# The last outputs of a_out and a_gate, and the first of the next linear, in two token halves

## The edit

The last three output tiles (units 5, 6 and 7) of a_out and of a_gate are made in two halves of 256 tokens: all three tiles for the first half of the tokens, then all three for the second. The norm behind them is made for each half by itself: squares, sums, root, spread, update of x, high and low moving parts. The next linear (a_ffn_in, a_in1 or b_pre_in0) makes its first four output tiles in two halves as well. The two halves of an output tile lie in different banks, the spread of the second half in the bank that held the sums. The diff, cut to its core:

```diff
-BACK_A = (2, 3, 0, 1, 4, 5, 6, 7)
+BACK_A = (2, 3, 0, 1, 4, 5, 6, 7, 2, 3, 4)
 A_TILES = tuple(range(9)) + (11, 12, 13, 14, 15, 16, 17, 9, 10)
+HALF = (slice(0, S // 2), slice(S // 2, S))
+SPLIT_FROM = 5
...
+        SPLIT_POST = [f"{n}{l}" for l in range(LAYERS) for n in ("a_out", "a_ple")]
+        SPLIT_PRE = ["a_ffn_in0", "a_in1", "a_ffn_in1", "b_pre_in0"]
...
+            def second_half(name, following):
+
+                u0, post = lin[following].u0, SPLIT_FROM
+                add_squares(name, post - 1, post + 2)
+                root(name, 0)
+                splits(u0 + 2)
+                add_squares(name, post + 3, post + 4)
+                splits(u0 + 3)
+                add_squares(name, post + 4, post + 5)
+                splits(u0 + 4)
+                add_squares(following, 0, 4)
+                root(name, 1)
+                add_squares(following, 4, 16)
+                root(following)
 
             def up_to(name):
...
+            def second_half(L, taken, following, gain):
+
+                i = SPLIT_FROM
+                taken(i + 3)
+                after_unit(L, 0, i)
+                taken(i + 4)
+                move(following, gain, 0)
+                after_unit(L, 0, i + 1)
+                square_x(following, 0)
+                move(following, gain, 1)
+                square_x(following, 1)
+                taken(i + 5)
+                after_unit(L, 0, i + 2)
+                for i in range(2, 16):
+                    move(following, gain, i)
+                    square_x(following, i)
 
...
+                    def scaled_to_bank(k):
+                        out, rstd = banks[6 + k % 2][:, at], banks[STAT if half else BCAST][:, at]
+                        if gain is None:
+                            last = nc.vector.tensor_tensor(out, y[:, k, at], rstd, ALU.mult)
+                        else:
+                            last = nc.vector.scalar_tensor_tensor(out=out, in0=y[:, k, at], scalar=col(gain, k),
+                                                                  in1=rstd, op0=ALU.mult, op1=ALU.mult)
+                        last.then_inc(dve_chain, 1)
+                        chain.n += 1
...
+                for half in range(2):
+                    spread_ready(norm, half)
+                    for k in range(KT + 1):
+                        if k < KT:
+                            update(k, half)
+                            if half == 0:
+                                beside(k)
+                        if k:
+                            low(k - 1, half)
+                        if half == 0 and k == 5:
+                            variance(norm, 1)
...
-            def three(bank, slot, tile, k, first, last):
+            def three(bank, slot, tile, k, first, last, half=None):
 
                 hi, lo = w_hi[:, slot, tile * P:(tile + 1) * P], w_lo[:, slot, tile * P:(tile + 1) * P]
-                nc.tensor.matmul(bank[:, :], hi, mvh[:, k, :], start=first, stop=False)
-                nc.tensor.matmul(bank[:, :], hi, mvl[:, k, :], start=False, stop=False)
-                return nc.tensor.matmul(bank[:, :], lo, mvh[:, k, :], start=False, stop=last)
+                at = part(half)
+                nc.tensor.matmul(bank[:, at], hi, mvh[:, k, at], start=first, stop=False)
+                nc.tensor.matmul(bank[:, at], hi, mvl[:, k, at], start=False, stop=False)
+                return nc.tensor.matmul(bank[:, at], lo, mvh[:, k, at], start=False, stop=last)
...
+            def halves(norm, product):
+
+                for half in range(2):
+                    for i in range(SPLIT_FROM, KT):
+                        for k in range(KT):
+                            last = product(i, k, half)
+                            if half and i == SPLIT_FROM + 1 and k == 4:
+                                spread(norm, 0)
+                        last.then_inc(unit_done if half else half_done, 1)
+                        if half and i == SPLIT_FROM:
+                            if norm.startswith("a_out"):
+                                pe.wait_ge(y_scaled, 11 * int(norm[-1]) + BACK_A.index(BCAST) + 1)
+                            sum_squares(norm, 0)
...
+                if name in SPLIT_PRE:
+                    half = 0
+                    for k in range(KT):
+                        pe.wait_ge(mv_lo, m0 + k + 1)
+                        for j in range(min(k, RING)):
+                            of_x(j, k)
+                        if k < RING:
+                            pe.wait_ge(w_lo_ready, L.u0 + k + 1)
+                            if after.startswith("a_ple"):
+                                pe.wait_ge(bank_free, L.e0 - 2 + min(k, 2))
+                            else:
+                                pe.wait_ge(y_scaled, 11 * int(after[-1]) + 9 + min(k, 2))
+                            for i in range(k + 1):
+                                of_x(k, i)
+                        if k == 3:
+                            sum_squares(after, 1)
+                        if k == 5:
+                            spread(after, 1)
+                    half, m0 = 1, m0 + KT
...
-                for i in range(RING, KT):
-                    partial(l, i, 0, KT)
+                partial(l, RING, 0, KT)
+                out = lin[f"a_out{l}"]
+
+                def product(i, k, half):
+                    if k == 0 and half == 0:
+                        pe.wait_ge(w_lo_ready, out.u0 + i + 1)
+                    n = i + 3 * half
+                    if k == 0 and half:
+                        pe.wait_ge(y_scaled, 11 * l + BACK_A.index(BACK_A[n]) + 1)
+                    return three(banks[BACK_A[n]], (out.u0 + i) % RING, k, k, k == 0, k == KT - 1, half)
+
+                halves(f"a_out{l}", product)
+
...
+            def gate_units(l):
+
+                L = lin[f"a_gate{l}"]
+
+                def product(i, k, half):
+                    if k == 0 and half == 0:
+                        pe.wait_ge(w_lo_ready, L.u0 + i + 1)
+                    n = i + 3 * half
+                    if k == 0:
+                        pe.wait_ge(bank_free, L.e0 + n - 3)
+                    return three(banks[LIN[n % 4]], (L.u0 + i) % RING, k, k, k == 0, k == KT - 1, half)
+
+                halves(f"a_ple{l}", product)
...
-                from_x(f"a_in{l}", lambda s: values_beside(l, s), 9)
+                from_x(f"a_in{l}", lambda s: values_beside(l, s), 9, "a_ple0" if l else None)
                 for n in range(SLOTS):
                     attention_slot(l, n)
                 attention_tail(l)
-                pe.wait_ge(y_scaled, 8 * l + BACK_A.index(STAT) + 1)
-                sum_squares(f"a_out{l}")
-                pe.wait_ge(y_scaled, 8 * l + BACK_A.index(BCAST) + 1)
-                spread(f"a_out{l}")
-                from_x(f"a_ffn_in{l}")
+                from_x(f"a_ffn_in{l}", after=f"a_out{l}")
                 down(f"a_ffn_out{l}")
 
                 for n in range(3):
...
-                from_x(f"a_gate{l}")
-                sum_squares(f"a_ple{l}")
-                spread(f"a_ple{l}")
+                from_x(f"a_gate{l}", units=SPLIT_FROM)
+                gate_units(l)
```

More of the change, by code:

```diff
@@ L448, in program, with part, blocks, used @@
             DIRECT.update({f"a_out{l}": KT - 1, f"a_ffn_out{l}": KT - 1, f"a_ple{l}": KT - 1})
-        SUMS, n_sums = {}, 0
+        SPLIT_POST = [f"{n}{l}" for l in range(LAYERS) for n in ("a_out", "a_ple")]
+        SPLIT_PRE = ["a_ffn_in0", "a_in1", "a_ffn_in1", "b_pre_in0"]
+        SQUARES, SQ, USED, STEP, SUMS, n_sq, n_used, n_step, n_sums = {}, {}, {}, {}, {}, 0, 0, 0, 0
         for n in NORM:
[L451 to L455, removed]
+            if n in SPLIT_POST:
+                parts = [(k, None) for k in range(SPLIT_FROM)] + [(k, h) for h in (0, 1) for k in range(SPLIT_FROM, KT)]
+            elif n in SPLIT_PRE:
+                parts = [(k, h) for h in (0, 1) for k in range(KT)]
+            else:
+                parts = [(k, None) for k in range(KT)]
+            SQUARES[n], SQ[n], USED[n], STEP[n], SUMS[n] = parts, n_sq, n_used, n_step, n_sums
+            n_sq += len(parts)
+            n_used += len(parts) - (2 if n in SPLIT_POST else 0)
+            n_step += 2 if n in SPLIT_POST else 1
+            n_sums += 2 if n in SPLIT_POST else n not in DIRECT
+        def part(half):
+            return slice(0, S) if half is None else HALF[half]
+        def blocks(half):
+            return range(TB) if half is None else range(2 * half, 2 * half + 2)
+        def used(name, i):
+            return USED[name] + i - (name in SPLIT_POST and i > KT - 1)
+        def sq_at(name, i):
+            k, half = SQUARES[name][i]
+            return sq[:, k % 4, part(half)]
+        def last_square(name, half):
+            return SQUARES[name].index((KT - 1, half))
+        GATE_ITEMS = SQUARES["a_ple0"]
+        def half_before(l, name):
+            return 6 * l + (3 if name == "a_gate" else 0)
+        XR, n_xr = {}, 0
```

(151 more changed lines are left out.)

147 lines of the change are left out of this document (84 added, 63 removed).

## The computation

```python
for l in range(DEPTH):
    h = rmsnorm(x, g_pre_mix[l])
    proj = h @ w_in[l]
    ...
    y = jnp.concatenate([y_a, y_b, y_c], axis=-1) @ w_out[l]
    x = x + rmsnorm(y, g_post_mix[l])
    h = rmsnorm(x, g_pre_ffn[l])
    gate, up = jnp.split(h @ w_ffn_in[l], 2, axis=-1)
    f = (jax.nn.silu(gate) * up) @ w_ffn_out[l]
    x = x + rmsnorm(f, g_post_ffn[l])
    e = p[l] @ w_ple_up[l]
    g = jax.nn.sigmoid(rmsnorm(x, g_ple_gate[l]) @ w_ple_gate[l])
    x = x + rmsnorm(e * g, g_ple_post[l])
```

## Where the time went without the edit

| what | value |
|---|---|
| median of 3 executions | 3431.64 us (3429.42 to 3431.77) |
| the profiled execution, its span | 3430.29 us, 3428.5 us |
| mean granted TensorE clock | 0.979 of full speed |
| TensorE matmul, busy | 3315.9 us, 97% of the span, 15424 instructions |
| GpSimd, VectorE, ScalarE, busy | 1642.0, 1177.2, 1158.4 us |
| TensorE busy / granted clock, 248 to 264 us (a_out0 to a_ffn_in0) | 9.65 of 16.00 us / 0.78 |
| the same, 694 to 712 us (a_gate0 to a_in1) | 7.29 of 18.00 us / 0.60 |
| the same, 948 to 964 us (a_out1 to a_ffn_in1) | 9.64 of 16.00 us / 0.78 |
| the same, 1395 to 1413 us (a_gate1 to b_pre_in0) | 7.55 of 18.00 us / 0.56 |

### Its profile

How to read it: one execution, slowest core, us unless ns; L and a number is a source line. 1 busy time by engine, 2 the same in 40 slices (tenths; PEclk the granted TensorE clock), 3 DMA queues, 4 the chain that set the end, 5 groups by cost and what they waited for, 6 DMA issues and landing times.

```text
span 3428.5 us, 42580 instructions
## 1 busy us (share of the span) xinstructions
PE 3315.9 (97%) x15424; PEld 2710.7 (79%) x15424; DVE 1177.2 (34%) x1770; ACT 1158.4 (34%) x1760; POOL 1642.0 (48%) x854
## 2 busy tenths in 40 slices
PE   8999999989999999899999999999999999799998
PEld 6777888777778887788888778888888888578887
DVE  4533124445331144411445232124312432421133
ACT  4743222438432233422333432222322233232222
POOL 6735444657254445644456334444544453154443
PEclk9999999989999999899999999999999999899998
DMA  4112222121122222322222122222222222022221
GB/s 150 44 54 88 96 98 98 68 97 42 45 91 97 93 98 74 108 98 92 97 88 91 56 68 92 93 97 98 94 98 98 97 94 74 31 80 98 98 98 55
DMA packets 80217, 293.78 MB, mean 86 GB/s; under 512 B 8907, under 2 KB 9291, under 8 KB 79852
## 3 DMA queue, kind: packets, MB, share of 16 engines
q1 hardware_dynamic: 78768, 286.06, 24.2%
q10 hardware_dynamic: 1340, 6.23, 0.5%
HBM read 290.15 MB, written 2.10 MB: 85 GB/s over the span
## 4 chain that ended last, share of the span: by engine, by line
PE 87%; POOL 4%; issue 3%; DVE 3%; ACT 1%; DMA 0%; POOLq 0%; SPq 0%; DVEq 0%; ACTq 0%
PE bank L1721 27%; PE bank L1722 27%; PE bank L1723 27%; POOL diag L628 1%; POOL w_lo L517 1%; PE bank L2093 1%; POOL scr L563 1%; PE bank L1766 1%; PE bank L2054 1%; PE bank L1748 1%; PE bank L2074 1%; PE bank L1919 0%; DVE mvl L1127 0%; PE bank L2289 0%; PE bank L1897 0%
## 5 line engine op out<-in xcount | busy, mean ns | idle before, releaser
L517 POOL TENSOR_TENSOR w_lo<-w_raw,w_hi 128x1024 fp32r<-128x1024 f32 x537 | 1313.5, 2449 | 1553.5 <-ACT w_hi L696 1553.1
L1721 PE MATMUL bank<-mvh,w_hi 128*128 128x512 f32 x4296 | 1704.8, 397 | 50.2 <-DVE mvl L1127 43.7
L1722 PE MATMUL bank<-mvl,w_hi 128*128 128x512 f32 x4296 | 1682.8, 392 | 0.0
L1723 PE MATMUL bank<-mvh,w_lo 128*128 128x512 f32 x4296 | 1682.4, 392 | 0.0
L696 ACT ACTIVATE w_hi<-w_raw 128x1024 fp32r<-128x1024 f32 x537 | 568.1, 1060 | 1832.6 <-PE bank L1723 1829.4
L1721 PEld LDWEIGHTS bank<-mvh,w_hi 128*128 128x128 f32 x4296 | 813.2, 189 | 245.1 <-DVE mvl L1127 42.6
L1723 PEld LDWEIGHTS bank<-mvh,w_lo 128*128 128x128 f32 x4296 | 813.0, 189 | 172.2
L1722 PEld LDWEIGHTS bank<-mvl,w_hi 128*128 128x128 f32 x4296 | 814.0, 189 | 162.8 <-issue 0.2
L1199 DVE TENSOR_TENSOR scr<-bank,rstd_b 128x512 f32<-128x512 f32 x264 | 181.3, 691 | 995.0 <-PE bank L1723 994.8
L1216 DVE TENSOR_TENSOR mvl<-big,mvh 128x512 fp32r<-128x512 f32 x132 | 270.0, 2056 | 346.6 <-ACT mvh L770 346.6
L628 POOL TENSOR_TENSOR diag<-diag,scr 128x512 f32<-128x512 f32 x105 | 146.7, 1397 | 36.0 <-ACT scr L716 29.5
(11 more groups left out here) (186 smaller groups left out, 1442.6 us busy)
## 6 DMA issues: line engine op xcount, KB each, us to landing
w_raw<-in_weights SPq DMA_DIRECT2D x537, 512.0 KB, 3.2
x<-in_x SPq DMA_DIRECT2D x4, 512.0 KB, 8.9
out_y<-y SPq DMA_DIRECT2D x4, 512.0 KB, 2.7
tab<-in_dist ACTq DMA_DIRECT2D x2, 640.0 KB
tab<-in_gmlp ACTq DMA_DIRECT2D x2, 640.0 KB
tab<-in_ret_dil ACTq DMA_DIRECT2D x1, 1280.0 KB
y<-in_p ACTq DMA_DIRECT2D x2, 512.0 KB, 3.5
y<-in_rotary ACTq DMA_DIRECT2D x1, 1024.0 KB
```

The source lines that it names most:

```text
L517: nc.gpsimd.tensor_tensor(w_lo[:, slot, :], w_raw[:, slot, :], w_hi[:, slot, :].bitcast(F32), ALU.subtract).then_inc(w_lo_ready, 1)
L1721: nc.tensor.matmul(bank[:, :], hi, mvh[:, k, :], start=first, stop=False)
L1722: nc.tensor.matmul(bank[:, :], hi, mvl[:, k, :], start=False, stop=False)
L1723: return nc.tensor.matmul(bank[:, :], lo, mvh[:, k, :], start=False, stop=last)
```

## Forecast, written ahead of the run

TensorE was taken as the bound (97% busy). Of 66 us lost at four boundaries, 12 us remain and half products cost 22 us: 66 - 12 - 22 = 32 us less, 3400 us, between 3384 and 3418.

## Timing with the edit

The kernel needs nearly the same time, 0.2% less.

| what | before | changed |
|---|---|---|
| median | 3430.88 us (3429.18 to 3434.26, 14 runs) | 3424.03 us (3421.43 to 3428.2, 14 runs) |
| ratio | | 0.998, 95% interval 0.9971 to 0.9988 |
| the profiled execution, its span | 3430.29 us, 3428.5 us | 3423.70 us, 3421.8 us |
| mean granted TensorE clock | 0.979 | 0.985 |
| TensorE matmul, busy | 3315.9 us, 15424 instructions | 3317.3 us, 16096 instructions |

The change makes the kernel 6.9 us faster (0.2%). The forecast was 32 us, and the time lies outside its range of 3384 to 3418 us.

The account below looks back on a forecast made before the run.

Parts of the forecast that it names:

- 66 us: Four boundaries behind a_out and a_gate: 12.3 us lost behind a_out, 20.9 us behind a_gate, about 66 us in all.
- The chain of the first half: Behind a_out and a_gate: first half's squares, sum, root and spread run under the second half's products.
- I put 2 us behind a_out and 4 us behind a_gate, 12 us in all: Loss remaining at the four boundaries, from ScalarE's last output and weights and GpSimd's weight splits queued behind: 12 us.
- 10.3 were forecast: Behind a_out: of 12.3 us lost to the norm chain and slower clock, 2 us should remain.
- The price of half products: Products of 256 columns at 0.13 us apiece: 0.8 us a unit, 28 units, 22 us in all.
- The rival by which a product would wait for its own 190 ns weight load: Half products wait for their load's full 192 ns: 3.7 us more a unit, about 3481 us; slower given 0.07.

## Looking back

### Why the prediction was wrong

The prediction was that the boundaries behind a_out and a_gate lose 66 us to the norm's chain and the slow clock, that halving leaves 12 us of that, that the half-width products cost 22 us, and that the time falls by 32 us, to 3400 us. It fell by 6.9 us, from 3430.88 to 3424.03 us (ratio 0.998, 0.9971 to 0.9988).

**The main cause.** The chain of the first half was hidden as forecast, but what it gave was taken back at the same places: the four boundaries (each from the end of the last undivided unit of a_out or a_gate to the end of the fifth unit of the next linear) together took 245.95 us before and 245.66 us after. VectorE's low moving parts read two operands from SBUF and are held while GpSimd splits weights. Behind a_out0 two of them took 1.99 and 2.60 us instead of 0.48. TensorE waited 1.68 and 1.86 us for these two, and its clock then fell to the lower level; with 0.74 us for another low part it waited 4.3 us in all. With one operand of these low parts taken from PSUM (other values, and nothing else altered), they took 0.48 us each, the four boundaries 227.98 us, and the kernel 3407.4 us: 16.6 us less than the changed kernel. The Trainium skill states the rule behind it, in SBUF — State Buffer, section "SBUF: two separate sides": GpSimd and a VectorE instruction with two SBUF inputs share a port pair as an exclusive lock, held for a whole instruction, and the loser blocks. The traces agree: 2.60 us beside GpSimd's 2.36 us split, and 0.41 us for a VectorE addition that has one operand in PSUM.

Why it hurt more after the change: before, the last weight split ended at 258.00 us, 2.1 us ahead of the first low part. The timeline of the kernel before:

```profile
255.65 2.35 POOL L517 TENSOR_TENSOR w_lo<-w_raw,w_hi 128x1024 fp32r<-128x1024 f32 x1
...
260.12 0.74 DVE L1127 SCALAR_TENSOR_TENSOR mvl<-x,cols,mvh 128x512 fp32r<-128x512 f32 x1
```

The shorter chain brings the low parts forward, to 255.36 and 257.94 us, while the three halved units end late and bring their weight splits back, to 254.70 and 257.90 us. The two now coincide. With the low parts' operand moved in the undivided kernel, the boundaries shrank by only 4.7 us; so of the hold's cost in the changed kernel (17.7 us) the larger part came with the change. The time gained, 6.9 us, came from elsewhere: the boundaries make 0.3 us of it, within the 3.7 us by which traces of identical boundary code differ, and nearly all the rest lies in stages that the change doesn't touch (last point below).

**Step by step.**

- "I put 2 us behind a_out and 4 us behind a_gate, 12 us in all" is the step that failed. From the end of a_out0's last undivided unit to the end of a_ffn_in0's fifth unit it took 57.6 us in both kernels. Eight units lie between: 43.5 us of products before (192 x 0.2267) and 45.8 us after (336 x 0.12 + 24 x 0.2267). So the rest fell only from 14.1 to 11.8 us, by 2.3 us where 10.3 were forecast. ScalarE's and GpSimd's queues were looked at, VectorE's low parts beside GpSimd's splits were not. Part of the error is in the 66 us themselves: they count the sums and spreads, which TensorE still has to make and now makes in two parts (behind a_out0 its products pause four times for them, by 0.81, 0.36, 0.81 and 0.36 us). Behind a_gate0 TensorE also waits 1.9 us for GpSimd's weight splits and 1.0 us for its additions of squares, since half units pass in 2.9 us and GpSimd needs some 3.9 us for a split and an addition. The hold is thus not the whole of the miss. Counted so, what the four boundaries take beyond their products was 71.8 us before, should have been about 18 us after, and was 62.6 us; with the low parts' operand in PSUM it was 44.9 us, still 27 us too many. Of the 44.9 us the sums and spreads of the halved norms make 9.4 us, TensorE's waits for splits and additions behind the two a_gates 5.8 us, and waits for low parts, no longer held themselves, 10.2 us; the rest was not taken apart. One hold stayed among it: behind a_gate0 VectorE's product of the gate and e, whose two operands lie in SBUF, took 1.37 us beside a weight split in place of 0.41 us, ahead of a low part for which TensorE waited 2.5 us.
- The price of half products was set too high. They start 0.12 us apart, not 0.13: 24 x (0.24 - 0.227) = 0.3 us a unit, 9 us in 28 units and not 22. The rival by which a product would wait for its own 190 ns weight load is refuted by the same number. The Trainium skill's TensorE: Matmul & The Clock Gate, section "Back-to-back issue gap", gives N/2.4 + 2.5 ns as the gap of isolated products of N columns. By that formula the gap is an estimated 109 ns at 256 and 216 ns at 512; here, with a weight load for each product, it was 120 and 227 ns, and the measurement decides.
- The clock was taken as a cost of the boundaries alone. Of the 6.7 us between the two profiled spans, 6.5 us lie between b_mix_out0 and b_post_out1, in code that the change doesn't touch (1307.4 against 1300.9 us), where TensorE had the lower clock for some 14 us less. The kernel before, with 1.36 us of needless work added far from the change, took 3426.5 us, 4.6 us less than without (3431.1 us beside it). Less the added work, the undivided kernel's medians were 3425.1 us (1.36 us added), 3424.7 (2.72 us) and 3429.7 (0.23 us), against 3424.0 for the change. So in two of three cases needless work alone brought the undivided kernel within 1.1 us of the changed one, and with the traces this says that most of the 6.9 us is owed to the clock in untouched stages and not to shorter boundaries. What decides which pattern of the clock a kernel's executions take was not settled.

### What to carry to other kernels

Before an overlap is counted as gained, list for every engine what it will do in the new moment, and look for VectorE instructions with two SBUF operands beside long GpSimd instructions: a 0.5 us step on the critical path became 2.6 us, and halving the step didn't halve the hold. With one operand read from PSUM, the hold was gone.

A difference of 0.2% in a kernel bound by TensorE should be looked for in the trace where the change acts, by marks such as the start of a given unit. If it isn't there but in untouched stages, add a microsecond of needless work to the old kernel and see whether that alone moves the time as much.

### What the runs showed of the hardware

- The granted clock of identical work differs between traces. Towards the end of eight products of 33 rows it fell to the lower level for 7 us in the kernel before and in none of the seven other kernels traced; from 182 to 200 us it was 1.00 before and 0.81 in a kernel whose code up to there is the same. In total the kernel before took 5 to 8 us more than the other seven for the same later stretch of 1300 us.
- Held low parts: the longest took 2.97 us against 0.73 us unheld at 512 columns (kernel before), and 2.62 against 0.47 us at 256 columns (changed kernel). The hold itself was nearly the same, 2.2 us. With one operand in PSUM all 64 took 0.47 to 0.49 us.
- At the higher clock, float32r products of 256 columns, each with a weight load of 190 ns, start every 0.12 us: the load is hidden although it takes longer than the product's own turn.
- A wait of 1.86 us for TensorE, soon after one of 1.68 us, was followed by the lower clock (products 0.21 us apart), a wait of 0.95 us after one of 0.17 us was not (clock 1.00 from 250 to 266 us).
